# RG-LRU gates: 64x64 tiles in the four quadrants of TensorE's array instead of 128x128 block-diagonal products

## The edit

Each 64x64 head becomes a product of its own. Gate 0 of a block uses the diagonal quadrants of the array (rows 0-63 to output partitions 0-63, rows 64-127 to 64-127), gate 1 the other two (rows 0-63 to partitions 64-127 and the reverse), so gate 1 comes out with its two heads swapped. ScalarE takes gate 1 out in two sigmoids of 64 partitions each, which swap them back; gate 0 stays one sigmoid of 128 partitions. The order of the products is block by block with both gates together, where it was gate by gate; TensorE waits for both banks of a block before its four products. The three PSUM banks, the layout of `gate_w` and the rest stay as they are.

```diff
+HEADS = (slice(0, P // 2), slice(P // 2, P))
@@
-        def gate_number(ct, direction, gate, b):
-            return ((2 * ct + direction) * 2 + gate) * NB + b
+        def gate_number(ct, direction, b, gate):
+            return ((2 * ct + direction) * NB + b) * 2 + gate
@@ ScalarE, gates()
-                    for gate in range(2):
-                        at = gb0 + (2 * direction + gate) * CT + ct
-                        for b, (s, w) in enumerate(TOKEN_BLOCKS):
-                            n = gate_number(ct, direction, gate, b)
-                            act.wait_ge(gate_mm, n + 1)
-                            if gate == 0:
-                                to = root[:, s:s + w]
-                            elif direction == 0:
-                                to = gated_x[:, s:s + w]
-                            else:
-                                to = gate_i[:, b % 2, :w]
-                                if ct * NB + b >= 2:
-                                    act.wait_ge(x_gated, ct * NB + b - (b >= 2) * 1 if b >= 2 else ct * NB)
-                            nc.scalar.activation(to, norm_banks[:, n % 3, :w], ACT.Sigmoid,
-                                                 bias=params[:, at:at + 1]).then_inc(gate_done, 1)
+                    decay_at, input_at = (gb0 + (2 * direction + gate) * CT + ct for gate in range(2))
+                    for b, (s, w) in enumerate(TOKEN_BLOCKS):
+                        n = gate_number(ct, direction, b, 0)
+                        act.wait_ge(gate_mm, n + 1)
+                        nc.scalar.activation(root[:, s:s + w], norm_banks[:, n % 3, :w], ACT.Sigmoid,
+                                             bias=params[:, decay_at:decay_at + 1]).then_inc(gate_done, 1)
+                        act.wait_ge(gate_mm, n + 2)
+                        if direction and ct * NB + b >= 2:
+                            act.wait_ge(x_gated, ct * NB + b - (b >= 2) * 1 if b >= 2 else ct * NB)
+                        to = gate_i[:, b % 2, :w] if direction else gated_x[:, s:s + w]
+                        for half in range(2):
+                            head, other = HEADS[half], HEADS[1 - half]
+                            last = nc.scalar.activation(to[head], norm_banks[other, (n + 1) % 3, :w], ACT.Sigmoid,
+                                                        bias=params[head, input_at:input_at + 1])
+                        last.then_inc(gate_done, 1)
...
@@ TensorE, gate_products()
-                    for gate in range(2):
-                        for b, (s, w) in enumerate(TOKEN_BLOCKS):
-                            n = gate_number(ct, direction, gate, b)
+                    for b, (s, w) in enumerate(TOKEN_BLOCKS):
+                        for gate in range(2):
+                            n = gate_number(ct, direction, b, gate)
                             if n >= 3:
                                 pe.wait_ge(gate_done, n - 2)
-                            pe.matmul(norm_banks[:, n % 3, :w], gate_w[:, 2 * direction + gate, :], x[:, s:s + w],
-                                      start=True, stop=True).then_inc(gate_mm, 1)
+                        for gate in range(2):
+                            n = gate_number(ct, direction, b, gate)
+                            for half in range(2):
+                                head, to = HEADS[half], HEADS[half ^ gate]
+                                last = pe.matmul(norm_banks[to, n % 3, :w], gate_w[head, 2 * direction + gate, head],
+                                                 x[head, s:s + w], start=True, stop=True)
+                            last.then_inc(gate_mm, 1)
```

More of the change, by code:

```diff
@@ L423, in gates @@
                     at = direction * CT + ct
-                    act.wait_ge(gate_done, gate_number(ct, direction, 1, 0))
+                    act.wait_ge(gate_done, gate_number(ct, direction, NB, 0))
                     if job:
@@ L791, in gate_x @@
                     for b, (s, w) in enumerate(TOKEN_BLOCKS):
-                        pool.wait_ge(gate_done, gate_number(ct, 1, 1, b) + 1)
+                        pool.wait_ge(gate_done, gate_number(ct, 1, b, 1) + 1)
                         nc.gpsimd.tensor_tensor(x[:, s:s + w], x[:, s:s + w], gate_i[:, b % 2, :w],
```

## The program it belongs to

```python
def rglru(x, h0, gate_w, gate_b, a_param, reverse):
    xh = x32.reshape(B, L, N_RNN_HEADS, RNN_HEAD_DIM)
    g = jnp.einsum('blhi,ghij->gblhj', xh, gate_w.astype(jnp.float32)).reshape(2, B, L, D_RNN)
    g = g + gate_b.astype(jnp.float32)[:, None, None, :]
    r = jax.nn.sigmoid(g[0])
    i = jax.nn.sigmoid(g[1])
    log_a = -RG_C * r * jax.nn.softplus(-a_param.astype(jnp.float32))
    a = jnp.exp(log_a)
    b = x32 * i * jnp.sqrt(-jnp.expm1(2.0 * log_a))
    A, Bc = lax.associative_scan(_lin_combine, (a, b), reverse=reverse, axis=1)
    return A * h0.astype(jnp.float32)[:, None, :] + Bc

h_f = rglru(xc, h0_f, p['rg_gate_w'][0], p['rg_gate_b'][0], p['rg_a'][0], False)
h_b = rglru(xc, h0_b, p['rg_gate_w'][1], p['rg_gate_b'][1], p['rg_a'][1], True)
```

## Baseline

| what | value |
|---|---|
| time, median of 3 | 3020.1 us |
| span of the profiled execution | 3025.6 us |
| TensorE busy | 2849.6 us, 94% |
| VectorE, ScalarE, GpSimd busy | 1564.3, 963.0, 672.0 us |
| mean granted TensorE clock | 0.977 |
| chain that ended last, TensorE's share | 52% |
| gate products (line 905), first and last start | 152.0 and 531.8 us |

### One profiled run, no edit

How to read it: one execution, slowest core, us unless ns; L and a number is a source line. 1 busy time by engine, 2 the same in 40 slices (tenths; PEclk the granted TensorE clock), 3 DMA queues, 4 the chain that set the end, 5 groups by cost and what they waited for, 6 DMA issues and landing times.

```text
span 3025.6 us, 38427 instructions
## 1 busy us (share of the span) xinstructions
PE 2849.6 (94%) x15332; PEld 2404.5 (79%) x15332; DVE 1564.3 (52%) x1730; ACT 963.0 (32%) x1630; POOL 672.0 (22%) x348
## 2 busy tenths in 40 slices
PE   5999999979999996799899999999999999999998
PEld 2878788867777875677788888888888888888886
DVE  6754564645555553555556556465564654333224
ACT  5443533235666663555410010100101113211112
POOL 3132432302222223344122222222222220000000
PEclk7999999989999997899999999999999999999999
DMA  6211211466766554354311111111111115322222
GB/s 237 71 60 66 82 60 66 135 223 217 225 219 217 169 190 133 117 157 139 126 51 64 57 50 36 50 36 57 50 36 51 52 46 183 129 78 75 77 84 78
DMA packets 184717, 321.36 MB, mean 106 GB/s; under 512 B 21454, under 2 KB 128334, under 8 KB 175310
## 3 DMA queue, kind: packets, MB, share of 16 engines
q1 hardware_dynamic: 161840, 270.35, 27.0%
q10 hardware_dynamic: 22752, 49.29, 4.8%
HBM read 210.07 MB, written 109.52 MB: 106 GB/s over the span
## 4 chain that ended last, share of the span: by engine, by line
PE 52%; DVE 4%; ACT 2%; DMA 1%; issue 1%; POOL 0%; SPq 0%; DVEq 0%; ACTq 0%; POOLq 0%
PE out_up_banks L2266 33%; PE out_up_banks L1707 17%; PE out_up_banks L2256 2%; DVE residual L2360 1%; DVE ffn_hidden L2423 1%; DVE ffn_hidden L2357 1%; PE out_up_banks L2237 1%; ACT ffn_hidden L2096 1%; ACT ffn_hidden L2103 0%; DMA up_w_whole<-w_up_in 0%; DMA out_w_whole<-w_out_in 0%; DMA normed<-normed_dram 0%; DVE ffn_hidden L2351 0%; ACT ffn_hidden L2089 0%; DVE out_w_lo L2324 0%
## 5 line engine op out<-in xcount | busy, mean ns | idle before, releaser
L2266 PE MATMUL out_up_banks<-xh_rest,up_w_hi 128*128 128x512 f32 (+2 forms) x1408 | 492.3, 350 | 11.2 <-DVE xl_rest L2377 8.9
L2266 PE MATMUL out_up_banks<-xh_rest,up_w_lo 128*128 128x512 f32 (+2 forms) x1408 | 492.0, 349 | 0.0
L2266 PE MATMUL out_up_banks<-xl_rest,up_w_hi 128*128 128x512 f32 (+2 forms) x1408 | 491.9, 349 | 0.0
L2423 DVE SCALAR_TENSOR_TENSOR ffn_hidden<-grid,params,ffn_hidden 128x2048 f32<-128x2048 f32 x176 | 457.4, 2599 | 24.6 <-DVE ffn_hidden L2420 0.2
L2266 PEld LDWEIGHTS out_up_banks<-xh_rest,up_w_hi 128*128 128x128 f32 x1408 | 265.7, 189 | 41.7 <-DVE xl_rest L2377 9.7
L136 POOL TENSOR_TENSOR up_w_hi<-up_w_whole,zero 128x1024 fp32r<-128x1024 f32 x44 | 127.4, 2895 | 771.3 <-PE out_up_banks L2266 753.6
L2266 PEld LDWEIGHTS out_up_banks<-xl_rest,up_w_hi 128*128 128x128 f32 x1408 | 265.8, 189 | 29.1
L2266 PEld LDWEIGHTS out_up_banks<-xh_rest,up_w_lo 128*128 128x128 f32 x1408 | 265.9, 189 | 27.6
L1707 PE MATMUL out_up_banks<-down_w,down_h_hi 128*128 128x512 f32 x952 | 254.8, 389 | 1.6 <-DVE down_h_lo L1783 1.6
L2420 DVE TENSOR_SCALAR ffn_hidden<-grid,params 128x2048 f32<-128x2048 f32 x22 | 49.5, 2250 | 365.0 <-ACT line L2140 365.0
L1783 DVE TENSOR_TENSOR down_h_lo<-down_h,down_h_hi 128x384 fp32r<-128x384 f32 (+1 forms) x152 | 73.0, 481 | 310.2 <-ACT down_h_hi L1748 310.1
(11 more groups left out here) (276 smaller groups left out, 5485.4 us busy)
## 6 DMA issues: line engine op xcount, KB each, us to landing
hidden_ff_dram<-ffn_hidden SPq DMA_DIRECT2D x22, 1088.0 KB, 4.8
up_w_whole<-w_up_in SPq DMA_DIRECT2D x44, 512.0 KB, 5.1
down_h<-hidden_ff_dram SPq DMA_DIRECT2D x88, 192.0 KB, 2.3
swap_f_first_dram<-f_sent ACTq DMA_DIRECT2D x64, 256.0 KB, 4.6
f_spectrum<-swap_f_first_dram SPq DMA_DIRECT2D x64, 256.0 KB, 4.5
swap_first_dram<-hy_sent ACTq DMA_DIRECT2D x64, 256.0 KB, 3.5
hy_spectrum<-swap_first_dram SPq DMA_DIRECT2D x64, 256.0 KB, 4.9
pre_dram<-in_result SPq DMA_DIRECT2D x15, 1088.0 KB, 4.0
```

Of the source, the lines that this page charges most:

```text
L2266: last = pe.matmul(out, weight[:, u, k], in_block(value, rest, b, k), start=(k == 0 and j == 0), stop=(k == KM - 1 and j == 2))
L2423: last = nc.vector.scalar_tensor_tensor(out=y, in0=window, scalar=weight, in1=y, op0=ALU.mult, op1=ALU.add)
```

## Timing with the edit

Slower: a run takes 1.6% more time than it did.

| | kernel before | changed kernel |
|---|---|---|
| time, median of 4 | 3020.45 us | 3072.4 us |
| range | 3017.73 to 3026.14 us | 3071.08 to 3073.55 us |
| span of the profiled execution | 3025.6 us | 3070.5 us |
| mean granted TensorE clock | 0.977 | 0.960 |
| gate products, matmul records | 160 | 320 |

The ratio is 1.0162 (95% interval 1.0149 to 1.0174): about 52 us slower, outside the forecast range.

A forecast was written before the change was run, and what follows sets the result against it. The prediction took TensorE to bound the input products, with ScalarE's three sigmoids a block setting its rhythm in gate jobs. Eight jobs, each 2.3 to 3.2 us longer, add 18 to 26 us: 3039 us forecast, range 3024 to 3056.

The forecast's parts named there:

- The input products are bound by TensorE, so a gate job's length goes into the time.: Input-product stage: TensorE sets the pace, its unit matmuls waiting only 3.1 us for ScalarE; a job takes about 8.5 us.
- The 67.6 us of busy time: Gate products of the eight jobs before the change: 44.4 + 13.7 + 9.5 us busy on TensorE, 3.1 us idle.
- Quadrants overlap.: Gate products: four small products of a 512 block take 0.9 to 1.9 us, against 1.85 us for two full ones.
- The alternative that was named, no overlap: Gate products: without any quadrant overlap a job takes about 15 us, the kernel 3073 us; no chance of its own.
- A sigmoid of 64 partitions costs as much as one of 128, three banks tie TensorE to ScalarE, and a job gets 2.3 to 3.2 us longer, 18 to 26 us for eight.: Gate jobs: three sigmoids of 0.69 us, 2.07 us a block, set TensorE's rhythm; eight jobs add 18 to 26 us.
- TensorE's gaps might also cost a little granted clock.: Gate jobs: TensorE's idle gaps might lower its granted clock a little; no size was given.
- the quadrants' shorter products as harmless at worst: Gate products: with overlapping quadrants, TensorE's own work shrinks or stays, 0.9 to 1.9 us against 1.85 us a block.

## Looking back

### Why the prediction was wrong

The direction was right (slower), the size was not: 3039 us forecast, 3024 to 3056 us as the range, 3072.4 us measured.

The main cause of the outcome: TensorE now waits inside every gate job for ScalarE to free a PSUM bank (2.2 us behind a job's first block, 0.75 to 1.03 us between the later ones), and the granted clock then goes from 2.4 to 1.2 GHz in each of the eight jobs and mostly stays there for the first 4 us or so of the unit behind. Waiting alone costs about 20 us and the clock about 30 us: with full 128x128 products in the same order and under the same three sigmoids the clock held and the kernel took 3042.85 us, and with the quadrants in their place it fell and the kernel took 3072.4 us.

- *The input products are bound by TensorE, so a gate job's length goes into the time.* Right. The jobs grew from 62.4 to 95.1 us in all, and the rest of the loss is in the units right behind them. The 67.6 us of busy time that the forecast added up for the jobs are more than their whole length of 62.4 us, since the rows count overlap twice; nothing hangs on it.
- *Quadrants overlap.* Right: at full clock the four products of a 512-token block take 1.09 us together, where one full 128x128 product takes 0.93 us on average and 1.02 us when it stands alone. The alternative that was named, no overlap, gave 3073 us, and the measured time is the same by chance; its mechanism is not there.
- *A sigmoid of 64 partitions costs as much as one of 128, three banks tie TensorE to ScalarE, and a job gets 2.3 to 3.2 us longer, 18 to 26 us for eight.* Right. With the new order and the three sigmoids, but with full 128x128 products, a job took 10.08 us against 7.86 us, and the kernel 3042.85 us, 20.5 us above the kernel before (3022.32 us on that chip). The 2.2 us more lie at the low end. The clock was 1.00 in those jobs.
- *"TensorE's gaps might also cost a little granted clock."* This is the step that failed, a term that was named and not sized. It was about 30 us: 3072.4 us with the quadrants against 3042.85 us with full products in the same order; against the kernel before as it ran beside each, it is 52 us and 20.5 us. Part of it is in the jobs (12.34 us against 10.08 us for most), part in the units behind (the first 12 us at a clock of 0.82). The forecast counted the quadrants' shorter products as harmless at worst. But in the wait for ScalarE a quicker product is a longer idle time: in a job that still ran at full clock (the kernel with two sigmoids a block, which leaves the heads of gate 1 swapped) the quadrant products were 4.73 us of work in 9.68 us, where two full products a block are 8.07 us of 10.08 us.

That it is the idle time and not the small tiles was shown from both sides. With a block's four quadrant products replaced by one full product of nearly the same length, gate 1's products being left out, the kernel took 3072.4 us, 1.0167 times its kernel before, where the changed kernel is at 1.0162. With full products and ScalarE slowed down, so that TensorE waited about 2.1 us between blocks, the clock fell in seven of eight jobs, to 0.86 in most. With the diagonal tiles alone in the old order (3023.76 us against 3022.32 us), and with the quadrants but a separate wait for each gate (3040.29 us), the clock stayed at 1.00 in the jobs, small tiles or not.

The fall of the clock hangs on one detail, the wait for both banks before a block's four products. With two sigmoids instead of three the kernel still took 3069.81 us, because TensorE and the first sigmoid took turns; with a wait for each gate of its own, and three sigmoids, it took 3040.29 us, at full clock in every job. That edit halved the idle time (2.5 us of a job in place of 4.7 us) and made the products overlap less, and it is not shown which of the two the clock answered to.

The Trainium skill, "TensorE: Matmul & The Clock Gate", Part 1, says of the clock that "the default state is throttled, and activity releases the throttle". The traces agree: in the changed kernel's late jobs the clock fell about 3 us after the job's start, within the wait of 2.21 us, and came back in the dense matmuls of the unit behind. The same skill, "TensorEngine Tiling (Array Packing)", section "PSUM Bottleneck", says that tiling speeds up TensorE but not the emptying of PSUM, which may become the bottleneck. That is what happened: 23.5 + 6.8 + 6.0 = 36.3 us of TensorE's idle time before gate products ended with a sigmoid.

What stays open is which pattern of work and waits brings the clock down. In the table, taken from one late job of each kernel, both the longest wait and TensorE's idle share go with the clock, but neither decides alone. With every product done twice the clock held in four of the eight jobs, three of them with the same wait of 2.2 us as where it fell. With gate 1 in sixteen pieces it held in the second job, with a wait of 2.40 us. With two sigmoids a block it held in the second job, with a wait of 2.48 us and TensorE busy for 4.73 of 9.68 us.

| kernel | longest wait in the job | busy of job, us | clock in the job |
|---|---|---|---|
| diagonal tiles, old order | 0.41 us | 7.75 of 8.16 | 1.00 |
| quadrants, a wait for each gate | 1.27 us | 7.55 of 10.02 | 1.00 |
| full products, new order | 1.35 us | 8.07 of 10.08 | 1.00 |
| the same, gate 1 in 8 pieces | 1.35 us | 8.07 of 12.44 | 1.00 |
| the same, gate 1 in 16 pieces | 2.08 us | 9.31 of 16.71 | 0.86 |
| quadrants, every product twice | 2.20 us | 11.27 of 15.93 | 0.79 |
| one full product a block | 2.21 us | 7.34 of 12.05 | 0.63 |
| changed kernel | 2.21 us | 7.67 of 12.34 | 0.62 |

Where the clock fell, the busy time holds products at half clock, so these shares are not those that led to the fall.

The quadrants themselves paid once the wait was filled. With the blocks spread through the next unit's matmuls the quadrants took 3015.04 us (before on the same chip: 3023.23 us), and with the first job left whole 3005.02 us (before: 3024.27 us). Full products spread in the same way gave nothing (3025.05 us against 3023.23 us), but both kernels that spread the first job lost some 6 us again to a stall behind it (9.01 and 8.50 us in place of 3.06 us). From job to job it is 54.84 us in the kernel before, 54.24 us with full products spread and 52.37 us with quadrants spread. Full products spread with the first job left whole were not run.

### What to carry to other kernels

Before speeding up products whose results leave through few PSUM banks, work out how long TensorE will then wait for a bank: if it already keeps pace with the evictions, a faster product only lengthens the wait, and the wait can take the clock from the products and from the work behind them (30 us here, more than the longer rhythm's 20 us). Fill the wait with independent matmuls. Letting each gate wait for its own bank only gave back the clock, but the kernel stayed 17 us slower than before (3040.29 us against 3023.23 us). The same quadrants were 52 us slower when a job was done at one go, and 19 us faster when spread through the next unit, with the first job left whole. And when a forecast names the clock, price it: take the stretch that would be at half clock and the time that its work would lose.

### What was not expected of the hardware

- Four fp32 products of 64x64x512 in the four quadrants take 1.09 us at full clock (eight records), against 0.93 us for one full 128x128x512 product. Two diagonal tiles together cost nearly what one full product costs (jobs of 8.16 against 7.86 us).
- More work on TensorE can be nearly free: every quadrant product done twice made the kernel 3074.64 us long, against 3072.4 us.
- The clock's fall reaches beyond the wait: behind a job of 12.34 us the next 12 us ran at 0.82 on average.
- The same waits do not always bring the clock down: with every product done twice, three jobs ran at 1.00 throughout and two at 0.79, all five with waits of 2.2 us behind the first block and 0.75 to 0.86 us between the later ones.
- Sigmoids of 64 partitions and 128 columns took 2.25 / 8 = 0.28 us each, of 512 columns 0.69 us with 64 or with 128 partitions.
